# One program block for a mixer and its experts: plan between routing steps, buffers in the mixer's tiles, h1 loads spread

### What is the reference?

```python
h = h + hybrid_mixer(rms_norm(h, g1), ...)          # mLSTM heads and gMLP groups, one input projection
h = h + hierarchical_moe(rms_norm(h, g2), ...)      # 32 experts in 4 groups, top 2 in the best group
out = rms_norm(h, final_g)

def expert_block(args):                             # 128 rows of one expert
    xblk, e = args
    hid = jax.nn.silu(xblk @ w_gate[e]) * (xblk @ w_up[e])
    return hid @ w_down[e]                          # 1024 -> 512 -> 1024
```

### What was edited?

There is one program block: each engine runs its mixer part and then its expert part. To make room for the experts' buffers while mixer tiles are alive, they are laid over tiles that the mixer no longer uses: the gate and up weights over `wqk`, `wvo`, `wuv`, `wout`, the down weights over `qkT[0]` and `xT`, four of the x buffers over `qkT[1]`, the plan over `gv`, `gu`, `og`. The 18 plan steps are put between the `places` steps of the last routing, and the one-hots of the last seven tiles (four before) are made by VectorE between routing steps. VectorE also clears the x buffers, now eight instead of six, which GpSimd did. Gate and up weights are asked for up to four blocks ahead instead of three, and x rows seven instead of five; the down weights stay at three. The h1 loads (13 in place of 14) wait each for a later block, and the final gain waits for the first. In the mixer's steps `y_right`, `logits`, one `conv_tap` and one pause are in other places.

```diff
+        wgu = [t[:].rearrange("p c n -> p (c n)") for t in (wqk, wvo, wuv, wout)]
+        wdn = [t[:].rearrange("p c n -> p (c n)") for t in (qkT[0], xT[1], xT[2], xT[0])]
+        xs = [qkT[1][:].rearrange("p c n -> p (c n)")[:, i * 1024:(i + 1) * 1024] for i in range(4)]
...
+        POOL_TILES = list(range(M_TAIL, NT - 7))
+        DVE_TILES = list(range(NT - 7, NT))
...
-            for m in range(M_TAIL, NT - 4):
+            for m in POOL_TILES:
                 one_hots(m)
...
+            def plan_weights():
+                e.wait_ge(s["woffT_pe"], 1)
+                e.tensor_copy(out=woff_i, in_=pf[2][:, 0:128]).then_inc(s["plan_w"], 1)
...
+                if is_main(T - 3):
+                    logits(T - 3)
                 pause(T, 2)
...
             G = NSUP - 1
+            e.wait_ge(s["O_pe"], NT)
+            for i in range(NXS):
+                e.memset(xs[i], 0.0).then_inc(s["zero_xs"], 1)
             top_1(G)
+            one_hots_last(NT - 7, 0)
             top_2(G)
...
             places_3(G)
+            plan_1()
             places_4(G)
+            plan_2()
...
             places_14(G)
+            plan_12()
+            one_hots_last(NT - 4, 0)
+            plan_13()
             places_15(G)
+            one_hots_last(NT - 4, 1)
+            plan_weights()
             places_16(G)
+            one_hots_last(NT - 3, 0)
...
             places_18(G)
-            e.wait_ge(s["O_pe"], NT)
-            e.wait_ge(s["route"], route_step(NSUP - 1, "slot"))
-            for m in range(NT - 4, NT):
-                one_hots_last(m)
+            plan_14()
+            one_hots_last(NT - 2, 0)
...
+            plan_18()
             table_add(NT, last=True)
-
-        with nc.Block() as block:
-            block.sync(sync_a)
...
+            plan_rows()
...
         def sync_b(e):
+            e.wait_ge(s["Y_pe"], 1)
             e.dma_start(out=fg_b[:], in_=bass.AP(final_g, 0, [[0, 128], [1, 1024]])).then_inc(s["ld_fg"], 16)
             for ti in range(NHP):
-                e.dma_start(out=hc[ti][:], in_=h1buf.ap()[ti * 128:(ti + 1) * 128, :]).then_inc(s["ld_hp"], 16)
+                e.wait_ge(s["Y_pe"], 2 * (10 + 6 * ti))
+                e.dma_start(out=hc[ti], in_=h1buf.ap()[ti * 128:(ti + 1) * 128, :]).then_inc(s["ld_hp"], 16)
...
             e.wait_ge(s["plan_w"], 1)
-            load_w(0)
+            load_gu(0)
+            load_gu(1)
+            for i in range(2):
+                e.wait_ge(s[f"x2_st{i}"], 16 * NT // 2)
+            e.wait_ge(s["zero_xs"], NXS)
             e.wait_ge(s["plan_x"], 2)
-            e.wait_ge(s["setup_b"], 3 + NXS)
             load_x(0)
             load_x(1)
-            load_w(1)
+            load_dn(0)
+            load_gu(2)
             load_x(2)
+            load_dn(1)
+            load_gu(3)
             load_x(3)
-            load_w(2)
-            load_x(4)
+            load_dn(2)
+            for t in range(4, 7):
+                load_x(t)
             for t in range(NBLK):
+                if t + 4 < NBLK:
+                    load_gu(t + 4)
+                if t + 7 < NBLK:
+                    load_x(t + 7)
                 if t + 3 < NBLK:
-                    load_w(t + 3)
+                    load_dn(t + 3)
                 if t:
                     store_y(t - 1)
-                if t + 5 < NBLK:
-                    load_x(t + 5)
...
         with nc.Block() as block:
-            block.sync(sync_b)
...
+            block.sync(sync)
```

More of the change, by code:

```diff
@@ L34 @@
 gate gb_pe gin gocol gt gu gv h1 h1_st0 h1_st1 h1_st2 hT_pe h_rs h_sq hid hidT kcast kt_pe ktm ld_c0 ld_const ld_d0 ld_d1 ld_d2 ld_d3 ld_fg
[L35 to L37 removed]
+ld_g1 ld_h0 ld_h1 ld_hp ld_ky0 ld_ky1 ld_ky2 ld_ky3 ld_ky4 ld_ky5 ld_ky6 ld_ky7 ld_r0 ld_r1 ld_r2 ld_s0 ld_s1 ld_w0 ld_w1 ld_w2 ld_w3
+ld_x0 ld_x1 ld_x2 ld_xs0 ld_xs1 ld_xs2 ld_xs3 ld_xs4 ld_xs5 ld_xs6 ld_xs7 lg m_e og oh oh_v out_st0 out_st1 out_st2 out_st3 pageT_pe plan plan_w plan_x
+q_halo q_pe q_tap qh_pe qk r_ex r_pe route setup_dve setup_pool sg smask spl sq_g sq_w ssy_g ssy_w tab u_pe v_pe v_rs v_sq ve vn w
 wcast wconv0 wconv1 wconv2 wconv3 woffT_pe wspT wspT_pe wsp_mask x2 x2T x2T_pe x2_st0 x2_st1 xT xT_pe x_rs x_sq xn xsT xsT_pe y yT yT_pe y_a
[L39 removed]
+y_b y_rs_g y_rs_w y_st0 y_st1 y_st2 y_st3 zero_xs
 """.split()
@@ L119, in build @@
         pw = sb([128, NT, 4], F32, "pw")
+        lane_b = sb([128, 128], BF16, "lane_b")
+        pcol = sb([128, 2], F32, "pcol")
+        hd = sb([128, NSTR], F32, "hd")
+        wqk = sb([128, 8, 1024], BF16, "wqk")
+        wvo = sb([128, 8, 1024], BF16, "wvo")
+        wuv = sb([128, 8, 1024], BF16, "wuv")
+        wout = sb([128, 8, 1024], BF16, "wout")
+        xT = [sb([128, 8, 512], BF16, f"xT{i}") for i in range(3)]
+        qkT = [sb([128, 8, 512], BF16, f"qkT{i}") for i in range(2)]
+        og = sb([128, 512], F32, "og")
+        gv = sb([128, 512], F32, "gv")
+        gu = sb([128, 512], F32, "gu")
         stA = contextlib.ExitStack()
@@ L127, in build @@
         ggv_b = sa([128, 512], F32, "ggv_b")
+        triu_f = sa([128, 128], F32, "triu_f")
+        ones_f = sa([128, 128], F32, "ones_f")
         g2_b = sa([128, 1024], F32, "g2_b")
@@ L152, in build @@
         xn = [sa([128, 1024], BF16, f"xn{i}") for i in range(2)]
-        xT = [sa([128, 8, 512], BF16, f"xT{i}") for i in range(3)]
         pre = [sa([128, 515], F32, f"pre{i}") for i in range(2)]
@@ L156, in build @@
         sg = [sa([128, 512], F32, f"sg{i}") for i in range(2)]
-        qkT = [sa([128, 8, 512], BF16, f"qkT{i}") for i in range(2)]
         junk_h = sa([128, 1024], BF16, "junk_h")
@@ L231, in build @@
         upto = posf[:].rearrange("p t x -> p (t x)")[:, 0:33]
-        lane_b = sa([128, 128], BF16, "lane_b")
-        pcol = sa([128, 2], F32, "pcol")
         ohp = sa([128, 2, NPG], BF16, "ohp")
         ohs = sa([128, 2, 2, 128], BF16, "ohs")
+        NXS = 8
+        NYS = 4
+        NHP = 13
+        PLAN_WOF = 13
+        PLAN_PERM = 18
+        wgu = [t[:].rearrange("p c n -> p (c n)") for t in (wqk, wvo, wuv, wout)]
+        wdn = [t[:].rearrange("p c n -> p (c n)") for t in (qkT[0], xT[1], xT[2], xT[0])]
+        xs = [qkT[1][:].rearrange("p c n -> p (c n)")[:, i * 1024:(i + 1) * 1024] for i in range(4)]
+        nbf, end, beg, le_e, le_p, pos = (gv[:, 32 * i:32 * i + 32] for i in range(6))
+        e_b, e_p, new, woff, head, blk = (gv[:, 192 + i:193 + i] for i in range(6))
+        wof = gu[:, 0:128]
+        perm = gu[:, 128:128 + NPG]
+        xf = gu[:, 224:224 + 3 * NPG].rearrange("p (k n) -> p k n", k=3)
+        woff_i = og[:, 0:128].bitcast(I32)
+        x_i = og[:, 128:128 + NPG].bitcast(I32)
+        y_i = og[:, 224:224 + NPG].bitcast(I32)
         stage = h1b[0:2]
@@ L324, in build, with one_hot_done @@
         M_TAIL = NTA + 2 - T_TAB
+        POOL_TILES = list(range(M_TAIL, NT - 7))
+        DVE_TILES = list(range(NT - 7, NT))
+        def one_hot_done(m):
+            if m < NT - 7:
+                return s["oh"], 6 * (m + 1)
+            return s["oh_v"], 6 * (m - NT + 8)
         def one_hot_tiles(m, k):
@@ L456, in one_hots @@
                     e.wait_ge(s["O_pe"], NT)
-                e.wait_ge(s["T_pe"], min(m, M_TAIL))
+                else:
+                    e.wait_ge(s["T_pe"], m)
                 for k in range(2):
@@ L823, in tensor_a @@
             e.wait_ge(s["tab"], M_TAIL)
-            for m in range(M_TAIL, NT):
+            for m in range(M_TAIL, NT - 4):
                 table(m)
+            e.wait_ge(s["plan"], PLAN_WOF)
+            e.transpose(out=pf[2][:, 0:128], in_=wof, identity=ident_f[:]).then_inc(s["woffT_pe"], 1)
+            for m in range(NT - 4, NT):
+                table(m)
+            e.wait_ge(s["plan"], PLAN_PERM)
+            e.wait_ge(s["tab"], M_TAIL + 1)
+            e.matmul(out=pf[2][:, 128:128 + NPG], lhsT=tab[:], rhs=perm[0:NPG, :], start=True, stop=True).then_inc(s["pageT_pe"], 1)
         def scalar_a(e):
@@ L1573, in spatial_turned, with one_hots_last @@
                     e.tensor_copy(out=wspT[:, half * 4:(half + 1) * 4, :].rearrange("p a b -> p (a b)"), in_=(Bu, Bv)[half][:]).then_inc(s["wspT"], 1)
-            def one_hots_last(m):
+            def one_hots_last(m, k):
                 p = (m // 4) % 2
[L1577 to L1582, removed]
+                pg, lo, hi = one_hot_tiles(m, k)
+                page, slot = pgf[p][:, k, m % 4:m % 4 + 1], slf[p][:, k, m % 4:m % 4 + 1]
+                e.wait_ge(s["route"], route_step(m // 4 + NPRE, "slot"))
+                e.tensor_scalar(out=pg, in0=lane_b[:, 0:NPG], scalar1=page, scalar2=None, op0=ALU.is_equal).then_inc(s["oh_v"], 1)
+                e.tensor_scalar(out=lo, in0=lane_b[:], scalar1=slot, scalar2=pcol[:, 0:1], op0=ALU.is_equal, op1=ALU.mult).then_inc(s["oh_v"], 1)
+                e.tensor_scalar(out=hi, in0=lane_b[:], scalar1=slot, scalar2=128.0 * (k * NT + m + 1), op0=ALU.is_equal, op1=ALU.mult).then_inc(s["oh_v"], 1)
```

(159 more changed lines are left out.)

91 lines of the change are left out of this document (21 added, 70 removed).

### What did one profiled run look like?

The page is one execution under the profiler, slowest core; times in us unless marked ns, Lnnn a source line. Parts: engine busy times, 40 slices in busy tenths (PEclk is TensorE's granted clock), DMA queues, the critical chain, the costliest instruction groups (busy, mean ns, idle before and its releaser), DMA issues.

```text
span 2048.8 us, 36786 instructions; the slowest of 8 cores (1927.9 to 2048.8 us)
## 1 busy us (share of the span) xinstructions
PE 1443.8 (70%) x9639; PEld 740.0 (36%) x9639; DVE 1068.1 (52%) x2398; ACT 911.5 (44%) x1714; POOL 905.7 (44%) x1163
## 2 busy tenths in 40 slices
PE   4677677998989999986336787887878877881000
PEld 2344343454544544443113333343333333340000
DVE  4776677887888988875501122222222222224576
ACT  5776667777777777554102222232222222221122
POOL 2112112343566666665733444454454454442224
PEclk9999899999999999998568899999998999996555
DMA  8699987999999999999296949889647366648997
GB/s 256 135 170 190 194 155 140 152 172 155 172 161 180 163 149 144 145 149 149 78 293 183 266 150 250 237 249 248 151 126 232 103 183 191 181 129 271 329 324 273
DMA packets 117751, 388.35 MB, mean 190 GB/s; under 512 B 35600, under 2 KB 36776, under 8 KB 108848
## 3 DMA queue, kind: packets, MB, share of 16 engines
q0 software_dynamic: 71680, 241.30, 57.0%
q1 hardware_dynamic: 36656, 119.53, 20.6%
q10 hardware_dynamic: 9216, 25.17, 4.0%
HBM read 677.10 MB, written 158.86 MB: 408 GB/s over the span
## 4 chain that ended last, share of the span: by engine, by line
PE 19%; DMA 10%; another core or an unknown queue 10%; ACT 4%; issue 4%; SPq 1%; DVE 1%; POOL 1%; ACTq 0%; DVEq 0%; POOLq 0%
PE pf L1931 9%; DMA wgu<-wgu_bf,woff_i 5%; PE pf L1939 4%; PE pf L1957 4%; DMA yc<-ytok 3%; DMA hp<-h1buf 2%; ACT xsT L1983 2%; SPq L1834 1%; PE ptr L1920 1%; ACT eg L1978 1%; PE ptr L1946 1%; DMA out<-hp 0%; DMA ytok<-ysb,y_i 0%; DVE hp L2082 0%
## 5 line engine op out<-in xcount | busy, mean ns | idle before, releaser
L1931 PE MATMUL pf<-wgu,xsT 128*128 128x512 bf16 x760 | 221.3, 444 | 149.8 <-ACT xsT L1983 119.2
L1983 ACT COPY xsT<-ptr 128x1024 bf16<-128x1024 bf16 x95 | 96.1, 1012 | 355.1 <-remote 203.6
L1858 POOL DMA_INDIRECT wdn<-w_dn,woff_i x95 | 94.0, 990 | 325.4 <-PE pf L1957 135.7
L1117 DVE SCALAR_TENSOR_TENSOR cacc<-pre,ccol,cacc 128x512 f32<-128x512 f32 x288 | 215.8, 749 | 21.1 <-ACT cacc L858 8.7
L528 PE MATMUL pf<-xT,wqk 128*128 128x512 bf16 x768 | 190.9, 393 | 5.2 <-issue 3.0
L1957 PE MATMUL pf<-wdn,hidT 128*128 128x512 bf16 x760 | 183.9, 386 | 14.9 <-DVE hidT L2064 9.4
L1939 PE MATMUL pf<-wgu,xsT 128*128 128x512 bf16 x760 | 191.4, 397 | 0.0
L2064 DVE COPY hidT<-ptr 128x512 bf16<-128x512 bf16 x95 | 40.3, 424 | 272.4 <-PE ptr L1946 196.8
L1931 PEld LDWEIGHTS pf<-wgu,xsT 128*128 128x128 bf16 x760 | 75.7, 107 | 280.9 <-issue 229.8
L1978 ACT ACTIVATE eg<-pf 128x512 f32<-128x512 f32 x95 | 56.7, 597 | 261.2 <-PE pf L1931 227.8
L2069 DVE COPY ysb<-pf 128x512 f32<-128x512 f32 x95 | 65.7, 691 | 198.0 <-PE pf L1957 106.0
(11 more groups left out here) (321 smaller groups left out, 3243.4 us busy)
## 6 DMA issues: line engine op xcount, KB each, us to landing
wgu_bf<-w_gu POOLq DMA_DIRECT2D x128, 512.0 KB, 14.2
yc<-ytok SPq DMA_DIRECT2D x64, 512.0 KB, 18.2
h1b<-x_main SPq DMA_DIRECT2D x32, 512.0 KB, 15.2
h1buf<-h1b ACTq DMA_DIRECT2D x32, 512.0 KB, 15.5
xb<-x_main SPq DMA_DIRECT2D x28, 512.0 KB, 16.3
hp<-h1buf SPq DMA_DIRECT2D x24, 512.0 KB, 13.1
out<-hp POOLq DMA_DIRECT2D x24, 512.0 KB, 8.3
xb<-x_pre SPq DMA_DIRECT2D x17, 512.0 KB, 7.5
```

Of the source, the lines that this page charges most:

```text
L1117: e.scalar_tensor_tensor(out=ca[:], in0=p[:, t:t + 512], scalar=cw[:, t, ch:ch + 1], in1=ca[:], op0=ALU.mult, op1=ALU.add).then_inc(s["con ...
L1858: e.indirect_dma_start(out=wdn[t % NSTR][:], out_offset=None, in_=w_dn.ap(), in_offset=bass.IndirectOffsetOnAxis(ap=woff_i[:, b:b + 1], ax ...
L1931: ins = e.matmul(out=pf[w][:], lhsT=xsT[w][:, kc, :], rhs=wb[:, kc * 1024:kc * 1024 + 512], start=(kc == 0), stop=(kc == 7))
L1983: e.copy(out=xsT[t % 2][:].rearrange("p c t -> p (c t)"), in_=ptr[0][:]).then_inc(s["xsT"], 1)
```

### What were the times without the change?

| what | us |
|---|---|
| median of 3 runs | 2047.23 (2034.74 to 2051.11) |
| the profiled execution, its own time | 2050.48 |
| its span, core 1, the slowest | 2048.8 |
| spans of cores 0 to 3 | 2031.8, 2048.8, 2001.6, 1991.5 |
| spans of cores 4 to 7 | 1927.9, 1939.8, 1949.5, 1956.8 |
| PE busy on core 1 | 1443.8 (70%) |
| VectorE (DVE) busy | 1068.1 (52%) |
| ScalarE (ACT) busy | 911.5 (44%) |
| GpSimd (POOL) busy | 905.7 (44%) |

### What happened to the run time?

The edit saved 5.9% of the run time.

The kernel took 1930.12 us (median of 4 executions, 1923.82 to 1986.06) against 2049.17 us before (4 executions, 2034.74 to 2063.70): a ratio of 0.941, with a 95% interval of 0.932 to 0.950. This ratio can't be taken as it stands. The kernel before ran 18 times more beside the experiments: 6 executions took 1977 to 2003 us and 12 took 2031 to 2137 us. By the six, about 55 us or 3% are the change's own, and some 65 us of the 119 are not shown to be. The changed kernel itself did not run beside those six; its variant with two program blocks did, and had a ratio of 0.974 to them.

What follows compares the result with a forecast made beforehand. The prediction took bytes queued from 1017 us to bound the experts' start: 26 and about 7 make 33 us saved, perhaps some 5 more from earlier weights, less 1 to 3 for returning h1 loads; 2010 us, range 1982 to 2034.

Steps and rivals of the forecast that it cites:

- some 5 us: Experts' stretch: gate and up weights asked for one block earlier may save some 5 us of the waits.
- A deeper queue of x rows removes no wait: Steady experts' stretch: TensorE is busy 160 of 200 us, so asking x rows further ahead removes no wait seen.
- The start: Between last mixer tile and steady experts: 26 us from h1 and gain loads moved, about 7 from earlier weights, 33 us.
- all on the path, since every later block follows: From the experts' start to the kernel's end: the whole 33 us saved at the start shortens the kernel.
- The memsets: Eight memsets on VectorE before the last routing: 8 us at GpSimd's 0.97 us each, 3 us at a third of it.
- The level: Whole kernel before the change: taken to need 2047 us, the base for the forecast.

### Why was the prediction wrong?

The prediction said 2010 us, 37 us less than before; the kernel took 1930 us, 119 us less. About 40 us are gate and up weights asked for one block earlier, about 15 us are the rest of the change, most likely the start of the experts, and some 65 us are the level of the kernel before, which no part of the change is shown to have moved.

The main cause of the gain that is the change's own is the weights' earlier request. With only that taken back (three blocks ahead, everything else of the change kept) the kernel took 1951 to 1977 us, and with the x rows' lead taken back instead 1916 to 1927 us, beside 1977 to 2003 us for the kernel before. So some 40 of about 55 us hang on the weights' lead, `load_gu(t + 4)` in the loop with `load_gu(3)` ahead of it. With the new order and depth of requests alone in the kernel before, the one execution that can be compared took 1937 us, 46 us less.

- **The term that was mis-sized: "some 5 us" for weights asked for one block earlier.** It measured about 40 us. I had sized it from the waits of core 1, the slowest, on which gate matmuls waited only 26.4 us for weights in the whole experts' stretch. On cores 4 to 7 the same wait was 82 to 94 us, in 22 to 27 pieces, before, and 25 to 38 us after. Core 1's blocks took 7.8 us (median) instead of 5.9 us, and its gate matmuls waited 119 us for late copies of the x rows on ScalarE. So its weights had more time to land, which is argued from these numbers. With the old order and depth of requests in the changed kernel, in an execution in which core 1's blocks took 6.8 us, it waited 38 us for the copies and 62.5 us for weights. The slowest core's trace was the wrong one to read this from.
- **"A deeper queue of x rows removes no wait" was right.** With x rows five blocks ahead instead of seven, all else changed, the kernel took 1916 to 1927 us, no more than with seven.
- **The start was sized about right, but "all on the path, since every later block follows" failed.** I gave it 33 us: 26 for 7.9 MB of h1 and gain rows that no longer stand ahead of the weights, and 7 for an earlier start. The profile after has the fourth block's gate 22.4 us earlier on the slowest core, and 39 us in the mean of all cores, of which some 11 us can be the difference between one execution of the mixer and another. At the end, all of the change but the order and depth of GpSimd's requests took about 1968 us against 1983 us before, 15 us (8 to 30 by the interval). With the h1 loads put back at the front of the changed kernel, the fourth block's gate came 17 us later on core 6, but its last block 3 us earlier, and the kernel took 1934 and 1937 us instead of 1924 to 1928. A delay at the start is partly made good, which fits that the DMA engines are full there until long after the start (0.97 of the time from 1080 to 1280 us on core 6): the same weights have to come, and the h1 rows with them. That this is why is argued, not shown.
- **The memsets were priced at their upper end.** I gave them 3 to 8 us on VectorE; they took 8.4 us on the path of the last routing. The weights' first gather came 7.0 us earlier (1017.87 against 1024.87 us on core 1), not the 18 us that would follow if nothing were added; on the other cores it came 17 to 34 us earlier. The prediction's own terms also give less than it wrote: 1006 us and 3 to 8 us of memsets are 3 to 8 us ahead of 1017 us, and not 5 to 9.
- **The level was wrong.** I took 2047 us as what the kernel before takes, while 6 of 18 later executions were at 1977 to 2003 us. About 65 us of the measured 119 us are this difference, which no part of the change was shown to make. Whether the change makes such executions rarer is open: 12 of 18 later ones of the kernel before took 2031 us or more, and none of 16 of the changed kernel and of its variants with two program blocks, with weights three blocks ahead and with x rows five ahead took over 1986.1 us; but with the h1 loads at the front 3 of 5 took 2023 us or more. The spans of the profile before did hint at it, with cores 4 to 7 at 1928 to 1957 us and cores 0 and 1 at 2032 and 2049 us for the same work.
- **The single program block and its missing meeting of engines** made no difference: with two blocks the changed kernel took 1918 to 1932 us.

A second effect goes with the waits. On core 6 before, the eight matmuls of a gate behind a long wait and behind a short one:

```profile
1096.35 3.57 PE L1931 MATMUL pf<-wgu,xsT 128*128 128x512 bf16 x8 [5.86 <-DMA wgu<-wgu_bf,woff_i]
...
1121.41 1.89 PE L1931 MATMUL pf<-wgu,xsT 128*128 128x512 bf16 x8 [0.45 <-DMA wgu<-wgu_bf,woff_i]
```

Behind a wait of 5.86 us the eight matmuls took 1.68 us longer. The granted clock was 0.52 from 1096 to 1100 us, nearly the 1.2 GHz level, and 1.00 from 1121 to 1123.5 us, the 2.4 GHz level. From 1280 to 1480 us the granted clock of this core was 0.95 before and 0.99 after, a mean over stretches at either level (windows, before and then after):

```profile
1280.00:1480.00 200.00, 180.78 (x1053) 88.24 (x1054) 52.33 (x87) 60.94 (x87) 114.75 (x115) 0.95 0.74 203
```

```profile
1280.00:1480.00 200.00, 192.54 (x1146) 95.99 (x1167) 58.37 (x97) 67.63 (x98) 131.02 (x130) 0.99 0.87 237
```

More matmuls (1146 against 1053) and more bytes (237 against 203 GB/s) fit into the same 200 us. The Trainium skill ("TensorE: Matmul & The Clock Gate", section "What's actually happening") has it that the half clock is the default and that activity releases it, and the trace agrees, with 3.57 us behind the long wait against 1.89 us behind the short one.

### What carries over to other kernels?

Read the waits of a stretch on every core, not on the slowest alone: where one group of cores has longer blocks than the other for the same work, its trace hides waits that bound the others. Where a gather refills a ring of buffers, look at what stands ahead of it in the queue of the engine that issues it: here the buffer had been free for 7.0 us, but its request stood behind a wait for a later matmul, and asking 0.8 us after the buffer is free was worth about 40 us. Bytes taken from in front of a stretch in which the DMA engines are full can be worth less at its end than at its start: here 17 us became 6 to 13 us. And run the kernel before often enough to know its level: here its first four executions, at 2035 to 2064 us, all lay above the 1977 to 2003 us that it also reaches.

### What did the runs show of the hardware that was not expected?

- On cores 0 to 3 ScalarE's copy of the transposed x rows often starts 2 to 4 us after the transposes start, with 0.8 us as the usual. On cores 4 to 7 no copy was later than 1.4 us, in any of the eight traces. Over cores 0 to 3 the lateness sums to 429 us before and 130 us after. With all of the change but its order and depth of requests it was 256 us, with weights three blocks ahead 290 us, with two program blocks 144 us, with x rows five ahead 138 us, and with the h1 loads at the front 189 us. It was also larger on the cores that took longest in an execution: cores 0 and 1 in the profile before (122 and 139 us), and cores 2 and 3 with only the new order in the kernel before (93 and 113 us, against 8 and 50 us on cores 0 and 1). So it goes with the weights' lead in part, and in part with something that comes and goes between executions. What it is stays open.
